# A two-layer conditioned decoder trunk on eight cores: another order of the first loads, key/value projection in plain float32, U ahead of ZV, and other places for the adaptive tiles

## The chip, the cores and the metric

One Trainium2 chip, eight cores. Each core computes 64 of the 512 rows, with the rows before them that it needs, and exchanges nothing with the others. The metric is the device time in microseconds (us) of the slowest core. MiB below is 1,048,576 bytes.

## The reference

For each of two layers, with D = 1024, 512 rows, 16 heads of 64 and 2 key/value heads:

```
mod = silu(c) @ ada_w[l] + ada_b[l]          # six vectors of 1024: sh1 sc1 g1 sh2 sc2 g2
h = rms_norm(x, norm1_w) * (1 + sc1) + sh1
q, k, v, z, gates = split(h @ w_in[l])       # z: u and v of the gMLP, 1024 each
y_attn = sliding_window_attention(rope(q), rope(k), v, sinks)      # window 128
u, zv = split(gelu(z));  y_sgu = u * (causal_mix(layer_norm(zv)) + b_s)
x += g1 * ((sig(ga) * (y_sgu @ proj_a) + sig(gb) * (y_attn @ proj_b)) @ w_out)
h2 = rms_norm(x, norm2_w) * (1 + sc2) + sh2
x += g2 * ((silu(causal_conv3(h2 @ w_gate)) * (h2 @ w_up)) @ w_down)     # 2816 wide
out = rms_norm(x, final_norm_w)
```

## The kernel before

**Blocks.** The weights come as one stream of 134 blocks, b = 0 to 133, of 1 MiB each (a slice of 256 output columns, 8 slices of 128 input rows; the third part of each D group has 6 slices). In each layer the order is KV, ZV0 to 3, U0 to 3, Q0 to 3, GA0 to 3 (each after a MIX), GB0 to 3, PA0 to 3, PB0 to 3, O0 to 3, then eleven pairs G and UP, then D in twelve parts. So in layer 0 KV is b = 0, O3 is b = 32, and the first blocks of the feed-forward net are b = 33, 34 and 35. `schedule()` writes the order out; every engine walks through the same list of users, and SyncE (SP) issues the loads in block order (L516 to L544), each as soon as the block that held its buffer is done (`w_done`). At first there are five buffers, so block b is issued when block b - 5 is done. From UP10 of layer 0 on there are more, and at most fifteen; three of these lie in the memory of the adaptive tiles and come free after the last of them.

**Rows.** Layer 0 works on 324 rows for keys and ZV and on 196 for the rest; layer 1 on 194 and 66.

**Precision.** `plain` (L648) multiplies in float32: each matmul stands in the trace as two rows. `HALVED` names the kinds that run instead with the weights split in a high and a low float32r part: ScalarE writes the high part (`hi`, L793, three blocks ahead), VectorE the low one (`lo`, L970, two blocks ahead). ScalarE calls `hi` for the block ahead before it takes up the result of the block before, and waits there for the load.

**Adaptive tiles.** `mod` is computed on VectorE: 96 tiles of 128 outputs (0.5 MiB each), each a dot with silu(c), 1.15 us from one to the next. Sixteen (`first_dots`: sc1 and sh1 of layer 0) are loaded ahead of everything, with x after the fourth. The other 80 stand in SP's queue among the weights, with a ring of six buffers (L533: a load waits until the dot six before it is done); `ADA_DOTS` says how many dots belong to which block, and VectorE makes them in `lo(b)`.

**Start.** silu(c), positions, constants and columns are loaded with DMAs, the first two as broadcasts to 128 partitions. After the sixteenth dot `norm` writes eight slices of h, each with its high part (ScalarE L844), its plain copy (L845) and its low part (VectorE L1052). Block 0 is loaded behind the sixteen tiles, split, and multiplied in three passes (L725, L726, L731).

**LayerNorm of ZV.** The Sqrt (L859) stands in U0; `layer_norm` in U1 to U3. LN0 (1 MiB) is issued ahead of U0's weights, MIXB and MIXW (1.27 MiB) ahead of Q0's.

Of the kernel before, what the change touches and what calls it, by code (L numbers as in the profile page):

```python
# [55 lines left out]
def rows_of(n):  # L56
# [11 lines left out]
C_FREQ = C_IDENT + P  # L68
C_SIGN, C_ROT, C_VALID = C_FREQ + 1, C_FREQ + 2, C_FREQ + 3
# [47 lines left out]
def schedule():  # L117
# [131 lines left out]
def trunk_kernel(nc, x, positions, consts, cols, cond, weights, ada0, ada, sinks, ln, mixw, mixb, out):  # L249
    users, blocks, tiles = schedule()  # L250
    by_name = {(u.kind, u.l, u.i): u for u in users if u.kind != "ADA"}
    ada_users = {u.i: u for u in users if u.kind == "ADA"}
# [30 lines left out]
    for l in range(DEPTH):  # L283
        o[0] = mixers
        HF.append(at(f"HF{l}", [P, DT, NM[l]], F32))
        after_h = o[0]
        YS.append(at(f"YS{l}", [P, DT, NM[l]], F32))
        if l == 0:
# [13 lines left out]
        o[0] = max(o[0], values + 4 * len(KEY_ROWS[l]) * SGU)  # L302
        assert (mixers + 4 * FT * 2 * NO[l] if halved(l, "D") else after_h + 4 * FT * NO[l]) <= o[0]
# [9 lines left out]
    assert o[0] - shared >= DT * ADA_FIRST * D * 4  # L313
    ANGLE = place("ANGLE", [P, 3, COLS_X], F32, o[0])
# [1157 lines left out]
```

## Time and profile before

| | |
|---|---|
| device time, three runs | 684.85, 687.31, 690.99 us; median 687.31 us |
| the profiled execution | 685.53 us, span of its slowest core 683.7 us |
| spans of the eight cores | 672.8 to 683.7 us, clock 0.941 to 0.954 |
| busy share: TensorE, VectorE, ScalarE | 85%, 60%, 34% |
| read from HBM by this core | 196.18 MB, mean 287 GB/s |
| the chain that ended last | PE 77%, DMA 7%, issue 7%, DVE 4%, SP's queue 3%, ACT 2% |

All times below are of core 1, from its first instruction. "Idle before <- X" names what an instruction waited for last. PEclk is the granted TensorE clock, 1.00 being 2.4 GHz and 0.50 being 1.2 GHz.

### The profile page before, as it was taken

How to read it: one execution, taken by the hardware profiler on the slowest of the kernel's cores; microseconds unless marked ns; L12 is line 12 of the kernel's file. 1: busy time of each engine (PE TensorE's matmuls, PEld its weight loads, DVE VectorE, ACT ScalarE, POOL GpSimd, SP SyncE). 2: the span in 40 equal slices, each digit the busy share in tenths (PEclk: the TensorE clock that was granted, in tenths of full speed). 3: DMA queues.
4: the chain of work that ended last, by engine and by line, in shares of the span. 5: the costliest groups of instructions: out<-in, count | busy, mean ns of one | idle time of the engine just before them, and what ended most of it. 6: DMA issues, size and time to landing. Idle time of an engine off the chain costs nothing.

```text
span 683.7 us, 14604 instructions; the slowest of 8 cores (672.8 to 683.7 us)
## 1 busy us (share of the span) xinstructions
PE 580.5 (85%) x6220; PEld 550.5 (81%) x6220; DVE 411.1 (60%) x907; ACT 229.7 (34%) x481; POOL 14.4 (2%) x30
## 2 busy tenths in 40 slices
PE   0319999999999999599999989959979767698695
PEld 0219999988889999499999989959957667687695
DVE  2788747788768554889888699876244301322112
ACT  1437121134322001486776463374212300132211
POOL 0000000021000000000000000000001000000000
PEclk9959999999999999799999989979999988799999
DMA  8999999988899999456777999999599999899940
GB/s 237 318 336 313 330 289 342 327 274 248 249 331 336 341 325 331 169 193 248 265 250 237 278 344 339 329 339 339 209 320 331 336 359 318 287 268 330 344 171 16
DMA packets 36096, 197.38 MB, mean 289 GB/s; under 512 B 5056, under 2 KB 5440, under 8 KB 19520
## 3 DMA queue, kind: packets, MB, share of 16 engines
q1 hardware_dynamic: 35600, 195.89, 86.1%
q8 instruction: 49, 0.80, 0.5%
q10 hardware_dynamic: 432, 0.56, 0.4%
q14 instruction: 15, 0.12, 0.1%
HBM read 196.18 MB, written 0.26 MB: 287 GB/s over the span
## 4 chain that ended last, share of the span: by engine, by line
PE 77%; DMA 7%; issue 7%; DVE 4%; SPq 3%; ACT 2%; ACTq 0%; DVEq 0%
PE PS L660 33%; PE PS L640 14%; DMA WS<-weights 7%; PE PS L641 6%; PE PS L678 6%; SPq L515 3%; PE PS L744 3%; PE PS L745 3%; PE PS L586 3%; PE PS L746 3%; PE PS L613 2%; PE PS L757 2%; PE PS L597 1%; DVE WL L976 1%; PE PS L731 1%
## 5 line engine op out<-in xcount | busy, mean ns | idle before, releaser
L660 PE MATMUL PS<-HF,WS 128*64 128x66 f32 (+1 forms) x2240 | 154.3, 256 | 14.7 <-issue 12.6
L660 PEld LDWEIGHTS PS<-HF,WS 128*64 128x64 f32 (+1 forms) x2240 | 145.5, 157 | 25.9 <-issue 23.9
L802 ACT ACTIVATE WH<-WS 128x2048 fp32r<-128x2048 f32 (+1 forms) x44 | 82.3, 1874 | 92.8 <-DMA WS<-weights 92.7
L986 DVE CUSTOM_DVE_ANT_0 ADA<-ADA,COND 128x1024 f32<-128x1024 f32 x80 | 95.5, 1219 | 29.3 <-DMA ADA<-ada 29.0
L640 PE MATMUL PS<-H,WH 128*128 128x392 f32 x352 | 104.0, 367 | 4.2 <-DVE H L1050 4.2
L976 DVE TENSOR_TENSOR WL<-WS,WH 128x2048 fp32r<-128x2048 f32 (+1 forms) x44 | 98.1, 2236 | 0.1
L641 PE MATMUL PS<-H,WL 128*128 128x196 f32 x352 | 89.5, 254 | 0.0
L640 PEld LDWEIGHTS PS<-H,WH 128*128 128x128 f32 x352 | 67.0, 190 | 4.7 <-issue 4.6
L641 PEld LDWEIGHTS PS<-H,WL 128*128 128x128 f32 x352 | 68.2, 194 | 0.0
L640 PE MATMUL PS<-FF,WH 128*128 128x388 f32 x176 | 53.7, 376 | 2.7 <-issue 2.7
L895 ACT ACTIVATE SM<-SM,NMX 128x257 f32<-128x257 f32 (+2 forms) x48 | 22.4, 468 | 90.7 <-DVE NMX L1253 90.7
L1204 DVE SCALAR_TENSOR_TENSOR CV<-PS,COL,CV 128x194 f32<-128x194 f32 (+1 forms) x88 | 24.9, 345 | 35.3 <-ACT CV L874 35.3
L641 PE MATMUL PS<-FF,WL 128*128 128x194 f32 x176 | 45.5, 258 | 0.0
L744 PE MATMUL PS<-WH,H 128*128 128x256 f32 (+2 forms) x160 | 45.0, 281 | 0.0
L745 PE MATMUL PS<-WL,H 128*128 128x256 f32 (+2 forms) x160 | 44.9, 281 | 0.0
L746 PE MATMUL PS<-WH,H 128*128 128x256 f32 (+2 forms) x160 | 44.9, 280 | 0.0
L640 PEld LDWEIGHTS PS<-FF,WH 128*128 128x128 f32 x176 | 34.7, 197 | 2.9 <-issue 2.9
L660 PE MATMUL PS<-YS,WS 128*64 128x66 f32 (+1 forms) x384 | 32.6, 273 | 4.1 <-issue 4.1
L641 PEld LDWEIGHTS PS<-FF,WL 128*128 128x128 f32 x176 | 35.2, 200 | 0.0
L660 PEld LDWEIGHTS PS<-YS,WS 128*64 128x64 f32 (+1 forms) x384 | 30.8, 169 | 5.2 <-issue 4.9
L660 PE MATMUL PS<-YA,WS 128*64 128x66 f32 (+1 forms) x384 | 31.2, 272 | 4.2 <-issue 4.2
L660 PEld LDWEIGHTS PS<-YA,WS 128*64 128x64 f32 (+1 forms) x384 | 30.7, 169 | 4.5 <-issue 4.5
(131 smaller groups left out, 789.5 us busy)
## 6 DMA issues: line engine op xcount, KB each, us to landing
WS<-weights SPq DMA_DIRECT2D x126, 1024.0 KB, 11.9
ADA<-ada SPq DMA_DIRECT2D x96, 512.0 KB, 12.5
WS<-weights SPq DMA_DIRECT2D x8, 768.0 KB, 14.4
LN<-ln SPq DMA_DIRECT2D x2, 1024.0 KB, 15.3
X<-x SPq DMA_DIRECT2D x1, 1296.0 KB, 16.2
MIXW<-mixw SPq DMA_DIRECT2D x2, 512.0 KB, 14.6
MIXB<-mixb SPq DMA_DIRECT2D x1, 784.0 KB, 12.1
CST<-consts SPq DMA_DIRECT2D x1, 768.0 KB, 29.1
```

The costliest lines, as they stand in the source:

```text
L640: mm(dst, WH[:, w, k, wc], x2, start=done + k == 0, stop=False)
L641: ins = mm(dst[:, 0, :], WL[w_slot[b]][:, k, wc], x2[:, 0, :], start=False, stop=last)
L660: ins = mm(PS[p0:p0 + width, 2 * u.slot + j, 0:n], WS[w_slot[b]][:, k, c:c + width], src[:, done + k, c0:c0 + n], start=done + k == 0, sto ...
L678: ins = mm(PS[h * OWN:(h + 1) * OWN, 2 * u.slot, 0:P], src[:, done + k, c0:c0 + OWN], WS[w_slot[b]][:, k, h * P:(h + 1) * P], start=done + ...
L744: mm(dst, xh, WH[:, w, k, :], start=k == 0, stop=False)
L745: mm(dst, xh, WL[w_slot[b]][:, k, :], start=False, stop=False)
L746: ins = mm(dst, xl, WH[:, w, k, :], start=False, stop=k == DT - 1)
L802: A(WH[:, piece(b), 0:kt], WS[w_slot[b]][:, 0:kt], ACT.Copy).then_inc(w_hi, 1)
L895: ins = A(c, c, ACT.Exp, bias=NMX[0:q, n % 2, h:h + 1], accum_out=DEN[0:q, n % 2, h:h + 1])
L976: v.tensor_tensor(WL[w_slot[b]][:, 0:kt], WS[w_slot[b]][:, 0:kt], WH[:, piece(b), 0:kt], ALU.subtract).then_inc(w_lo, 1)
L986: v.tensor_tensor_reduce(tile, tile, COND[:], 1.0, 0.0, ALU.mult, ALU.add, accum_out=ADA_SUM[:, n:n + 1]).then_inc(ada_sum, 1)
L1204: ins = v.scalar_tensor_tensor(c, result(u)[:, a, tap:tap + NO[l]], w, c, ALU.mult, ALU.add)
```

## The change

The columns of sc1 and sh1 arrive in pairs, one of each per slice of h, with x after the second pair and block 0 after the fifth. c and positions come as one row and are spread by matmuls against a row of ones; of the constants and columns only small parts come first, the rest behind U3's weights. Slices of h are written once, in float32, by ScalarE; KV is no longer halved, runs slice by slice, and the high and low parts of h are made after it. U stands ahead of ZV, the LayerNorm goes to Q0 to Q2 and its Sqrt to Q0; LN0, MIXB and MIXW are issued ahead of GA0's weights. `ADA_DOTS` is another: up to O3 it has 71 dots where it had 63, and none in D. YA, GA, MIXB0 and LN0 move into the memory of H. There are fifteen buffers for weights in the end, as before.

```diff
-HALVED = (("KV", "ZV", "G", "UP", "D"), ("KV", "ZV"))
-ADA_DOTS = {"ZV": (2, 3, 3, 3), "U": (1,) * 4, "Q": (1,) * 4, "GA": (3,) * 4, "GB": (3,) * 4, "PA": (3, 2, 3, 2),
-            "PB": (1, 2, 1, 2), "O": (1,) * 4, "UP": (0, 1) * 5 + (0,)}
-ADA_DOTS_DOWN = (2, 1, 1)
+HALVED = (("ZV", "G", "UP", "D"), ("ZV",))
+ADA_DOTS = {"U": (0, 1, 1, 1), "ZV": (4,) * 4, "GA": (4,) * 4, "GB": (4, 3, 4, 3), "PA": (3,) * 4,
+            "PB": (2,) * 4, "O": (1, 1, 0, 0), "UP": (1,) * 9 + (0,) * 2}
...
-        for kind in ("ZV", "U", "Q"):
+        for kind in ("U", "ZV", "Q"):
...
+        YA.append(place(f"YA{l}", [P, DT, NM[l]], F32, h_at))
+        GA.append(place(f"GA{l}", [P, DT, NM[l]], F32, h_at + 2 * one))
         if l == 0:
-            LN.append(place(f"LN{l}", [P, 2, SGU], F32, o[0]))
-        YA.append(at(f"YA{l}", [P, DT, NM[l]], F32))
-        GA.append(at(f"GA{l}", [P, DT, NM[l]], F32))
-        if l == 0:
-            MIXB.append(at(f"MIXB{l}", [P, GROUPS, NM[l]], F32))
+            MIXB.append(place(f"MIXB{l}", [P, GROUPS, NM[l]], F32, h_at + one))
+            LN.append(place(f"LN{l}", [P, 2, SGU], F32, h_at + 2 * one))
...
-            sp.dma_start(COND[:], cond.to_broadcast([P, D])).then_inc(cond_in, 16)
-            for n, j in enumerate(first_dots):
-                if n == DT // 2:
...
+            sp.dma_start(CROW[0:1, :], cond).then_inc(cond_in, 16)
+            for k in range(DT):
+                for j in (SC1 * DT + k, SH1 * DT + k):
+                    sp.dma_start(ADA0[j][:], ada0[j]).then_inc(ada0_in[j], 16)
+                if k == 1:
                     sp.dma_start(X[:], x).then_inc(x_in, 16)
-                sp.dma_start(ADA0[:, j, :], ada0[j]).then_inc(ada0_in[j], 16)
+                if k == DT // 2:
+                    load_weights(0)
+                    sp.dma_start(CST[:, 0:C_VALID], consts[:, 0:C_VALID]).then_inc(const_in, 16)
             for b, (l, kind, i, kt) in enumerate(blocks):
-                if (l, kind, i) == (0, "U", 0):
-                    sp.wait_ge(mod_ready, ADA_FIRST)
+                if b == 0:
+                    continue
+                if (l, kind, i) == (0, "GA", 0):
+                    sp.wait_ge(w_done, first_b[0, "ZV", 3] + 1)
                     sp.dma_start(LN[0][:], ln[0:1].to_broadcast([P, 2, SGU])).then_inc(ln_in, 16)
-                if (l, kind, i) == (0, "Q", 0):
                     sp.dma_start(MIXB[0][:], mixb[0:1, :, 0:NM[0]].to_broadcast([P, GROUPS, NM[0]])).then_inc(mix_in, 16)
                     sp.dma_start(MIXW[:], mixw[0]).then_inc(mix_in, 16)
...
-                if b == first_b[0, "ZV", 3]:
-                    sp.dma_start(CST[:, C_MASK:], consts[:, C_MASK:]).then_inc(masks_in, 16)
+                load_weights(b)
+                if b == first_b[0, "U", 3]:
+                    sp.dma_start(COL[:, V_N2:], cols[:, V_N2:]).then_inc(rest_in, 16)
+                    sp.dma_start(CST[:, C_VALID:], consts[:, C_VALID:]).then_inc(masks_in, 16)
                     sp.dma_start(SINK[:].rearrange("p l t h -> p (l t h)"), sinks.to_broadcast([P, DEPTH * HEADS])).then_inc(sinks_in, 16)
...
-                width = HD if u.l else P
+                width = P if n > P else HD
...
+            pe.wait_ge(pos_row, 1)
+            mm(PS[:, 6, 0:COLS_X], ONES[0:1, :], POSF[0:1, :], start=True, stop=True).then_inc(pos_spread, 1)
+            pe.wait_ge(cond_in, 16)
+            for a in range(2):
+                ins = mm(PS[:, 4 + a, :], ONES[0:1, :], CROW[0:1, a * 512:(a + 1) * 512], start=True, stop=True)
+            ins.then_inc(cond_spread, 1)
...
+                    plain(u, HF[l], 0, NI[l], lambda k: pe.wait_ge(h_plain, DT * l + k + 1), before)
                 elif u.kind == "ZV":
                     b = u.blocks[0]
                     w = piece(b)
                     wait_lo(pe, b)
+                    if i == 0:
+                        pe.wait_ge(h_ready, 2 * DT * l + DT)
...
-                    wait_mod(act, 6 * l + 3 * (i % 2))
+                    if i % 2 == 0:
+                        if i:
+                            wait_mod(act, 6 * l + SH1)
+                        for k in range(DT):
+                            if not i:
+                                act.wait_ge(ada0_sum, 2 * k + 2)
+                                act.wait_ge(wsc_ready, k + 1)
+                            act.wait_ge(xn_ready, DT * l + k + 1)
+                            A(HF[l][:, k], HF[l][:, k], ACT.Identity, bias=mod_cols(l, SH1)[:, k:k + 1],
+                              scale=WSC[:, k:k + 1]).then_inc(h_plain, 1)
+                    else:
+                        for k in range(DT):
+                            act.wait_ge(h_pre, k + 1)
+                            A(H[l][:, k, 0, c0 - IN0[l]:], HF[l][:, k, c0 - IN0[l]:], ACT.Copy).then_inc(h_hi, 1)
+                elif u.kind == "KV":
                     for k in range(DT):
...
+                        act.wait_ge(h_plain, DT * l + k + 1)
+                        A(H[l][:, k, 0, :], HF[l][:, k], ACT.Copy).then_inc(h_hi, 1)
...
-                    if i == 0:
-                        act.wait_ge(ln_var, l + 1)
-                        A(SD[:], MV[:, :, 1], ACT.Sqrt, bias=EPSC[:, 0:1]).then_inc(ln_root, 1)
+                elif u.kind == "Q" and i == 0:
+                    act.wait_ge(ln_var, l + 1)
+                    A(SD[:], MV[:, :, 1], ACT.Sqrt, bias=EPSC[:, 0:1]).then_inc(ln_root, 1)
...
+                l, c0 = u.l, norm_start(u.i)
+                tile = HF[l][:, k, c0 - IN0[l]:]
+                if u.i % 2:
+                    v.scalar_tensor_tensor(tile, X[:, k, c0:], WSC[:, k:k + 1], RMS[:, 0:COLS_X - c0],
+                                           ALU.mult, ALU.mult).then_inc(nt_scaled, 1)
+                else:
+                    v.tensor_tensor(tile, X[:, k, c0:], RMS[:, 0:COLS_X - c0], ALU.mult).then_inc(xn_ready, 1)
...
+                        dve.wait_ge(h_hi, 2 * DT * l + k + 1)
+                        v.tensor_tensor(H[l][:, k, 1, :], HF[l][:, k], H[l][:, k, 0, :], ALU.subtract).then_inc(h_ready, 1)
...
+                        dve.wait_ge(ln_root, l + 1)
+                        link(v.reciprocal(RSV[:], SD[:]))
+                        dve.wait_ge(ln_in, 16 * (l + 1))
+                    if i < len(KEY_ROWS[l]):
+                        layer_norm(l, i)
...
+                for n in range(*{DT // 2: (0, 4), DT // 2 + 1: (4, 6), DT // 2 + 2: (6, 8)}.get(k, (0, 0))):
+                    norm_tile(users[1], n)
+                for j, total in ((SC1 * DT + k, ADA_SUM[:, SC1 * DT + k:SC1 * DT + k + 1]), (SH1 * DT + k, mod_cols(0, SH1)[:, k:k + 1])):
+                    dve.wait_ge(ada0_in[j], 16)
+                    v.tensor_tensor_reduce(ADA0[j][:], ADA0[j][:], COND[:], 1.0, COL[:, V_ADAB + j:V_ADAB + j + 1],
+                                           ALU.mult, ALU.add, accum_out=total).then_inc(ada0_sum, 1)
+                dve.wait_ge(ada0_sum, 2 * k + 1)
+                v.scalar_tensor_tensor(WSC[:, k:k + 1], ADA_SUM[:, SC1 * DT + k:SC1 * DT + k + 1], 1.0, column(0, V_N1 + k),
+                                       ALU.add, ALU.mult).then_inc(wsc_ready, 1)
```

## Rows read from the trace of the kernel before

**Rows 1.** DMA queues and issues: out<-in, queue, count, KB each, us from issue to landing.

```profile
COND<-cond SPq DMA_DIRECT2D x1, 512.0 KB, 7.7
...
CST<-consts ACTq DMA_DIRECT2D x1, 227.5 KB, 12.4
POS<-positions ACTq DMA_DIRECT2D x1, 162.0 KB, 7.9
COL<-cols ACTq DMA_DIRECT2D x1, 156.0 KB, 13.6
```

**Rows 2.** Timeline: start, us, engine, line, out<-in, [idle before <-releaser]. The start.

```profile
30.25 1.23 DVE L1291 CUSTOM_DVE_ANT_0 ADA<-ADA,COND 128x1024 f32<-128x1024 f32 x1 [0.45 <-DMA ADA<-ada]
...
35.67 1.22 DVE L1291 CUSTOM_DVE_ANT_0 ADA<-ADA,COND 128x1024 f32<-128x1024 f32 x1 [0.34 <-DMA ADA<-ada]
...
36.82 2.17 DVE L1101 RECIPROCAL RMS<-RMS 128x324 f32<-128x324 f32 x1
...
45.60 1.91 ACT L802 ACTIVATE WH<-WS 128x2048 fp32r<-128x2048 f32 x1 [13.91 <-DMA WS<-weights]
...
48.77 0.61 PE L725 MATMUL PS<-H,WH 128*128 128x324 f32 x1 [18.99 <-DVE H L1052]
...
58.96 0.28 PE L744 MATMUL PS<-WH,H 128*128 128x256 f32 x1
```

**Rows 3.** Windows: from:to, us, busy of PE, PEld, DVE, ACT, POOL, PEclk, DMA share, GB/s.

```profile
50.00:54.00 4.00, 4.00 (x20) 4.00 (x19) 4.00 (x10) 4.00 (x11) 0.00 (x0) 0.63 1.01 341
93.00:137.00 44.00, 44.00 (x261) 42.64 (x260) 28.21 (x67) 9.15 (x19) 2.29 (x4) 1.00 0.99 324
137.00:188.00 51.00, 51.00 (x362) 44.89 (x361) 41.49 (x127) 18.08 (x73) 6.86 (x12) 1.00 0.84 256
188.00:277.00 89.00, 89.00 (x568) 85.36 (x567) 54.73 (x129) 14.94 (x45) 0.00 (x0) 1.00 0.99 333
290.00:390.00 100.00, 100.00 (x685) 99.91 (x684) 86.39 (x121) 63.97 (x83) 1.63 (x2) 0.99 0.72 241
390.00:448.00 58.00, 55.26 (x364) 55.06 (x363) 50.66 (x67) 29.70 (x29) 0.00 (x0) 0.94 1.00 337
448.00:452.00 4.00, 1.20 (x8) 0.90 (x7) 4.00 (x6) 1.91 (x1) 0.00 (x0) 1.00 1.01 317
```

**Rows 4.** Timeline of SP's queue: loads issued when ZV3, Q3 and GA3 were done.

```profile
93.42 0.33 SPq L540 DMA_DIRECT2D WS<-weights  x1
...
138.69 0.58 SPq L540 DMA_DIRECT2D WS<-weights  x1
...
182.31 0.43 SPq L540 DMA_DIRECT2D WS<-weights  x1
```

**Rows 5.** The chain that ended last: start, us, what. U0 to Q1.

```profile
93.39 31.84 PE PS L660 x192
```

**Rows 6.** Timeline of VectorE: a half of a layer_norm, and Q0's rotation.

```profile
114.87 1.28 DVE L1222 SCALAR_TENSOR_TENSOR VT<-VT,RSV,LN 68x1024 f32<-68x1024 f32 x1
...
119.98 0.59 DVE L1075 STREAM_SHUFFLE TMP<-PS 128x392 f32<-128x392 f32 x1
```

**Rows 7.** Timeline from 255 us: end of the mixers of layer 0.

```profile
256.08 21.39 PE L660 MATMUL PS<-M,WS 128*128 128x196 f32 x128
...
278.06 1.91 ACT L802 ACTIVATE WH<-WS 128x2048 fp32r<-128x2048 f32 x1 [2.29 <-DMA WS<-weights]
...
281.03 0.75 DVE L1190 SCALAR_TENSOR_TENSOR X<-PS,MOD,X 128x196 f32<-128x196 f32 x2
```

**Rows 8.** The chain again, from D's end to ZV0 of layer 1.

```profile
448.69 2.29 DVE WL L976
...
458.19 0.50 PE PS L725
...
465.85 0.14 PE PS L744
```

**Rows 9.** Timeline of ScalarE, layer 1.

```profile
491.11 1.28 ACT L859 ACT_TABLE_LOAD   x1
```

More of the change, by code:

```diff
@@ L72 @@
 C_END = C_MIX + MIXES * P
-V_ADAB, V_N1, V_N2, V_CW, V_CB = 0, 6 * DT, 7 * DT, 8 * DT, 8 * DT + CONV * FT
-V_LAYER = V_CB + FT
-V_FN = DEPTH * V_LAYER
+V_FREQ, V_SIGN, V_ROT, V_ADAB = range(4)
+V_N1, V_N2, V_CW = (V_ADAB + n * DT for n in (6, 7, 8))
+V_CB = V_CW + CONV * FT
+V_LAYER = V_CB + FT - V_ADAB
+V_FN = V_ADAB + DEPTH * V_LAYER
 V_END_COLS = V_FN + DT
@@ L128, in add @@
             dots = 0
-            if l == 0 and kind == "D" and i < 3:
-                dots = ADA_DOTS_DOWN[n]
-            elif l == 0 and kind in ADA_DOTS:
+            if l == 0 and kind in ADA_DOTS:
                 dots = ADA_DOTS[kind][i]
@@ L301, in trunk_kernel @@
         VT.append(place(f"VT{l}", [P, len(KEY_ROWS[l]), SGU], F32, values))
[L302 to L303 removed]
+        o[0] = max(o[0], values + 4 * len(KEY_ROWS[l]) * SGU,
+                   mixers + 4 * FT * 2 * NO[l] if halved(l, "D") else after_h + 4 * FT * NO[l])
         if l == 0:
@@ L312, in trunk_kernel @@
     MWM = at("MWM", [P, 4, 2, CHUNK], F32)
-    assert o[0] - shared >= DT * ADA_FIRST * D * 4
-    ANGLE = place("ANGLE", [P, 3, COLS_X], F32, o[0])
+    in_h = 4 * DT * 2 * NI[0] // (4 * D)
+    ADA0 = [place(f"ADA0{j}", [P, D], F32, h_at + 4 * D * j if j < in_h else mixers + 4 * DT * NI[0] + 4 * D * (j - in_h))
+            for j in range(ADA_FIRST * DT)]
+    assert mixers + 4 * DT * NI[0] + 4 * D * (ADA_FIRST * DT - in_h) <= o[0] + 4 * DT * NM0
     CV = place("CV", [P, 2, 2, NO[0]], F32, o[0])
@@ L761, in _ @@
                 elif u.kind in ("U", "Q", "GA", "GB"):
-                    if u.kind == "U" and i == 0:
-                        pe.wait_ge(h_plain, DT * (l + 1))
-                    plain(u, HF[l], 0, NM[l], never, before)
+                    plain(u, HF[l], MAIN0[l] - IN0[l], NM[l], never, before)
                 elif u.kind == "PA":
@@ L773, in _ @@
                 elif turned(u) and u.kind == "UP":
-                    by_rows(u, HF[l], OUT0[l] - MAIN0[l], never, before)
+                    by_rows(u, HF[l], OUT0[l] - IN0[l], never, before)
                 elif turned(u):
@@ L1016, in norm_ahead @@
                 weight = COL[:, u.l * V_LAYER + (V_N2 if second else V_N1):][:, 0:DT]
+                if u.i == 1:
+                    dve.wait_ge(rest_in, 16)
                 link(v.scalar_tensor_tensor(WSC[:], mod_cols(u.l, 3 * second + 1), 1.0, weight, ALU.add, ALU.mult))
-                if not u.i:
-                    for k in range(3):
-                        norm_tile(u, k)
             def norm(u):
@@ L1379, in core_constants, with rotation_columns @@
     return c
+def rotation_columns():
+    inv = (np.float32(THETA) ** (-np.arange(0, ROT, 2, dtype=np.float32) / np.float32(ROT))).astype(np.float32)
+    d = np.arange(P) % HD
+    freq = np.where(d < ROT, inv[d % (ROT // 2)], 0.0)
+    sign = np.where(d < ROT // 2, -1.0, np.where(d < ROT, 1.0, 0.0))
+    return np.stack([freq, sign, np.where(d < ROT, -2.0, 0.0)], axis=1).astype(np.float32)
 def by_column(a):
```

177 lines of the change are left out of this document (62 added, 115 removed).

## The prediction

> **What bounds the kernel now.** I read the windows by stage first [rows 3]. TensorE is busy for 44.00 of 44 us, 51.00 of 51 and 89.00 of 89 from 93 to 277 us, and 100 of 100 from 290 to 390. So from its first matmul to O3, and in the feed-forward net of layer 0, TensorE's work sets the pace. The same rows show the transfers right behind it: DMA share 0.99 from 93 to 137 and from 188 to 277, at 324 and 333 GB/s. Only from 137 to 188 is there slack (share 0.84, 256 GB/s): 51 x (1 - 256/333) = 11.8 us of it. Then I read the timeline at the two places where TensorE stands still. At the start [rows 2] block 0 lands at 45.60, the first matmul of KV is at 48.77 and the first of ZV0 at 58.96. At the end of the mixers [rows 7] O3 ends at 256.08 + 21.39 = 277.5 us, but the last pair of x is updated only at 281.03. The reason is ScalarE's row: it gets block 35 at 278.06 (`hi`, three blocks ahead, after 2.29 us of waiting for the load), and the squares that VectorE adds before it takes up O3 stand behind it. So the second norm of layer 0 starts 281.03 - 278.06 = 3.0 us after block 35 has landed, whatever TensorE does. The same again in D [rows 8]: TensorE's last matmul ends at 448 + 1.20 = 449.2 [rows 3], VectorE is still in a `lo` (448.69, 2.29 us) and x follows at 450.98. KV of layer 1 is at 458.19 and ZV0 at 465.85.
>
> The profiled execution took 685.53 us, the median of the runs is 687.31, 1.8 above. I work out differences on the profile's clock and take them off the median.
>
> **The start.** The sixteen tiles, x and block 0 come first in both kernels. What leaves that stretch is the broadcast of c (512 KB), that of the positions (162), most of the constants (227.5, of which 64 stay) and most of the columns (156, of which 30 stay) [rows 1]: 963 KB, 0.94 MiB. Tiles land there at a pace that the dots show: the 9th dot starts at 30.25 and the 12th at 35.67, after 3 tiles, 5.42 us; 1.81 us a tile, 3.6 us a MiB [rows 2]. 0.94 x 3.6 = 3.4, and 3.0 at the mean pace of the stream (below); I take 3.2, so that the last of the group lands at 42.4 instead of 45.6. It is now the pair of slice 7. VectorE is about as late: from the fourth pair at 28 us on it has a reciprocal (2.17 [rows 2]), eight products of 324 columns (0.45 each, an estimate: the shuffle of 392 took 0.59 [rows 6]; 3.6), eight dots at 1.15 (9.2) and four small scale columns (0.25, 1.0), in all 16.0, to 44.2. ScalarE writes slice 7 (0.55, an estimate; the first slice's high and low part together took the 1.3 from 45.60 + 1.91 to 48.77), TensorE multiplies it with two matmuls. A float32 row of 196 columns takes 31.84/192 = 0.166 us [rows 5], so 324 columns take 0.274, and a matmul of two rows 0.55 at 2.4 GHz or 1.10 at 1.2 GHz. KV ends at 44.2 + 0.55 + 2.2 = 47.0. U0 follows at once; its block has been the next in the queue (42.4 + 3.2 = 45.6). In the kernel before KV was done at 58.96. That is 12.0 us earlier. But U0 starts at 1.2 GHz (in the kernel before KV itself did: its first row took 0.61 us, and the granted clock was still 0.63 on average from 50 to 54 [rows 2, 3]); I charge 2 us. **TensorE is 10.0 us ahead.** Were its clock up already it would be 12; were the tiles no faster than before, 6.8. The spreads by matmul (five rows of up to 512 columns, under 3 us) lie where TensorE has nothing else; they wait for single rows of 4 KB and less, which I take to land before the first tile is whole. The first split (1.91 on ScalarE) and the third pass of KV go; the high and low parts of h (8 x 0.55 on ScalarE, as many on VectorE) now lie under U0 and U1, 11 us of TensorE's work, and are wanted by ZV0 only.
>
> The columns' rows become 236 bytes. By the Trainium skill (DMA: Bandwidth & Descriptors, Specifications) a transfer under 512 bytes is not at line rate; for 30 KB I leave it out.
>
> **LayerNorm in Q.** U's 21.2 us and ZV's (58.96 to 93.42 [rows 2, 4], 34.5) change places, so Q0 ends at 93.42 + 21.2 + 5.3 - 10.0 = 109.9. LN0 is now issued behind block 12. In the queue after the start group there are then 12 blocks, 1.0 MiB of constants, 19 tiles (9.5) and LN0 itself (1): 23.5 MiB. At 3.175 us a MiB (below) it lands at 42.4 + 74.7 = 117.1. VectorE has rotated Q0 by 112.1 and waits 5.0 us. Behind it on VectorE stand the layer_norm (2 x 1.28), Q1's rotation (0.59 + 3 x 0.55), the next layer_norm and the first mask and maximum (about 1.2): 117.1 + 2.6 + 2.2 + 2.6 + 1.2 = 125.7 [rows 6]. TensorE wants the latter for its third scores, ahead of Q3, at 109.9 + 5.3 + 6.6 = 121.8 (Q2 with its first two scores, 5.3 and an estimated 1.3). It loses 3.9, with what follows 4. So on TensorE's own path O3 ends at 277.5 - 10.0 + 4 = 271.5.
>
> **The tiles moved ahead.** Up to block 35 the kernel before has, behind block 0: 35 blocks, 0.77 MiB of masks and sinks, LN0, MIXB and MIXW 2.27, and 63 tiles, 31.5; 69.5 MiB. It takes from 45.60 to 278.06 [rows 2, 7], 232.5 us, less the slack of 11.8: 220.7/69.5 = 3.175 us a MiB. The changed kernel has 35 blocks, 1.03, 2.27 and 71 tiles, 35.5; 73.8 MiB. The ring lets the tiles of GA go out while weights are still queued, 3 MiB to each 10.9 us of TensorE there ((182.31 - 138.69)/4 [rows 4]), which is 9.5 us of transfers, but there is a backlog: block 18 is the 36.8th MiB and lands at 42.4 + 116.8 = 159.2, and its buffer is free when GA0 is done, near 138.7 - 6.0 + 10.9 = 143.6. I take it that the queue never runs dry. Block 35 then lands at 42.4 + 73.8 x 3.175 = 276.7, which is **1.4 us earlier**, and the second norm follows 3.0 later, as now, since its wait is the same. This is the main step: the 10.0 us won at the start are TensorE's, and of them the queue keeps little: 4.3 MiB of transfers take back 13.7, the slack returns 11.8, and the earlier end of the start group 3.2. TensorE's own 271.5 is hidden under it, and so is LayerNorm's stall. Bounds: with the rate of 390 to 448 us, 337 GB/s [rows 3], or 3.11 us a MiB, block 35 lands at 272; with the 324 of 93 to 137, or 3.24, at 281.5.
>
> **Feed-forward of layer 0.** TensorE is busy throughout [rows 3]. It has nine dots there where it had five, 4 x 1.15 = 4.6 us on a VectorE with 86.39 of 100 busy. Nothing. D loses its twelve tiles. TensorE is busy in D for 55.26 of 58 us, and the gap is one, so that transfers were hidden there: nothing again. At D's end there is no more `hi` and `lo` for the next three blocks, since KV and U are plain. x is updated at 449.2 and not at 450.98: **1.7 us**.
>
> **KV of layer 1** starts as soon as a slice is scaled: 0.4 us less than a tile, high part and low part. It has 32 rows of 194 columns (width 128 by the new rule in `plain`), 0.164 us each at 2.4 GHz, 5.3 in all, and 2 more for a start at 1.2 GHz as in layer 0: 7.3 us, where 458.19 to 465.85 is 7.7 [rows 8]. Together 0.8; I take **1.0 us**.
>
> **Layer 1's order.** `lo` of ZV0's block lies under U. Between ZV3 and MIX0 now stand four blocks and not eight. Over them lie the Sqrt's table load, 1.28 [rows 9], two layer_norms at 2.6 and two rotations (under 2.2 each [rows 6]; the tiles have a third of the columns, so about 1.3): 9.1 us on VectorE. TensorE has four Q blocks, by columns 66/196 x 5.3 = 1.8 each, and the scores between them, 8 us or more. I charge **+1.0**; nothing (all under the scores) and 4 (with the larger rotations and the wait for Q0) are its bounds. On the table load there is a rule: by the Trainium skill (ScalarE: Activation LUTs, What ACT_TABLE_LOAD costs) a switch costs 2.66 us with its drain, while the row shows 1.28 and the activation right behind it. By the page this step would cost 1.4 more.
>
> **Sum.** -1.4 - 1.7 - 1.0 + 1.0 = -3.1 us; 687.31 - 3.1 = **684.2 us**. A measurement here can tell about 1%, 6.9 us, from no change.
>
> **Rivals.** *A, TensorE's path decides, because the queue is faster.* With a deeper backlog it may run at 337 GB/s or above [rows 3]. At 3.11 us a MiB block 35 lands at 271.9, and O3 ends at 271.5. x is then updated at 274.9 or a little earlier, 6.1 to 8 us ahead of 281.03; with the other steps (-1.7 in all) -8 to -10: 678. For it speaks that the row at 390 us is the same mix of tiles and weights; against it that 59 us of the stream pass at 324. The Trainium skill (DMA: Bandwidth & Descriptors, Specifications) puts the limit of HBM for one core at about 358 GB/s; at that TensorE's path would decide by far. No stretch of rows 3 comes near it.
>
> *B, the slack is not recovered.* SP's queue is one line: a tile waits in it for the dot six before, and the weights stand behind it. VectorE makes the dots four at a time, behind masks and layer_norms. If the queue runs dry by 11.8 us, as before, block 35 lands at 288.5, and the sum is -3.1 + 11.8 = +8.7: 696. It is slower by 1% from 10 us of dryness on. Against it speaks the backlog.
>
> *C, VectorE's wait for LN0 or for tiles holds up the attention for more.* It starts to count when TensorE's path passes 276.7, that is with 5 us more than the 4 charged; a stall of 12 gives +3 more: 687.
>
> *D, the gain of the start stays.* If the second norm didn't wait for block 35, -10 + 4 - 1.7 = -7.7, as in A.
>
> **Chances.** My forecast, 681 to 687: 0.50. A with D, 674 to 681: 0.25. C, to 691: 0.14. B, above 691: 0.11. Faster by over 1% (below 680.4) is nearly all of A, 0.26; slower (above 694.2) most of B, 0.09; within 1%, 0.65. The range goes from 676 to 692.
>
> **What would show it.** The first row of U0 near 47 us. LN0's wait on VectorE near 113 to 117, and a gap of TensorE near 122. ScalarE's `hi` of block 35 near 276.7; if it is at 272, A. DMA share near 0.99 from 137 to 188; if it is below 0.9, B. x of D right behind the last matmul. I am wrong if the order of the queue or its rate differs from what I took, since the sum hangs on 234 us of transfers: 1% of it is 2.3 us.

## The result and the profile after

Beside each other the changed kernel ran in 713.35 us (median; 700.10 to 714.14 in 8 executions) and the kernel before in 684.94 us. The ratio is 1.0235, 95% interval 1.0195 to 1.0275; it is not that of the medians, since it leaves out executions more than 1.5% above the fastest or with one die slower than the other at a lower clock, and of the changed kernel's only two remain (700.10 and 702.47 us). It is **slower**, clear of the noise, though the interval leaves open whether by 2%; the forecast was 684.2 us with a range of 676 to 692.

Two things are mixed in this number, and only the second was among the rivals. Every core of the changed kernel had a mean granted clock of 0.925 or less there, also in those two executions (0.909 to 0.920), where the kernel before has 0.941 to 0.954 in its profile. The same kernel ran again on two chips. On one it stood at 715.45 us, with such clocks. On the other it had executions at full clock and a ratio of **1.0059 (1.0010 to 1.0108)**. There three of its executions have all eight cores at 0.94 or more, at 691.30, 692.12 and 694.06 us, and five of the kernel before, at 687.00 to 688.77. So what the program itself costs is about 4 us, on that chip; the rest comes with the clock.

First the clock. In the first profile, two windows of core 0 and then two of core 7 (columns as in [rows 3]):

```profile
core 0: 697.6 us, clock 0.916
core 7: 711.7 us, clock 0.876
```

```profile
188.00:277.00 89.00, 80.14 (x492) 75.60 (x489) 53.86 (x123) 10.21 (x39) 0.00 (x0) 0.96 1.00 334
300.00:400.00 100.00, 100.00 (x601) 100.00 (x601) 83.98 (x111) 62.57 (x77) 0.00 (x0) 0.81 0.68 240
...
130.00:290.00 160.00, 160.00 (x884) 147.58 (x883) 105.94 (x272) 29.01 (x113) 6.80 (x12) 0.81 0.90 290
320.00:470.00 150.00, 150.00 (x903) 150.00 (x901) 115.84 (x145) 83.72 (x98) 2.37 (x2) 0.81 0.89 261
```

In 100 us of the feed-forward net core 0 makes 601 matmuls at 0.81 where core 1 of the kernel before made 685 at 0.99 [rows 3]: 12% fewer. Cores 6 and 7 have two such stretches and a span of 711.5 and 711.7, cores 0 and 1 one and 697.6 and 696.4.

The rest is read from an execution at full clock of the same kernel (e13), core 1, whose span is 687.3 us. First the windows that answer to [rows 3]:

```profile
93.00:137.00 44.00, 34.09 (x202) 31.45 (x201) 31.45 (x74) 6.11 (x16) 3.89 (x4) 0.88 1.00 326
137.00:188.00 51.00, 50.18 (x352) 43.37 (x351) 43.94 (x131) 17.97 (x73) 6.82 (x12) 1.00 0.82 246
188.00:277.00 89.00, 78.98 (x480) 73.83 (x480) 55.19 (x125) 10.12 (x39) 0.00 (x0) 0.96 1.00 329
301.00:408.00 107.00, 105.79 (x705) 103.55 (x704) 96.52 (x139) 69.42 (x89) 0.90 (x2) 0.99 0.82 260
408.00:459.00 51.00, 51.00 (x355) 50.81 (x354) 31.34 (x37) 21.05 (x21) 0.00 (x0) 1.00 0.90 309
```

TensorE was busy for all of the first three windows. Now it stands still for 10 us in the first and for 10 in the third, and the transfers still have their pause from 137 to 188, 246 GB/s where 256 were.

The timeline of TensorE and VectorE at the start (to [rows 2]) and where Q and the LayerNorm are (to [rows 6]):

```profile
29.33 9.31 PE L664 MATMUL PS<-HF,WS 128*128 128x324 f32 x24 [4.73 <-DMA WS<-weights]
...
43.77 0.01 DVE L1072 LOAD_MASK_SELECT TMP<-PS  x1 [2.27 <-PE PS L664]
...
101.70 1.23 DVE L989 CUSTOM_DVE_ANT_0 ADA<-ADA,COND 128x1024 f32<-128x1024 f32 x1 [2.50 <-DMA ADA<-ada]
...
107.73 1.07 DVE L1128 BATCH_NORM_STATS2 BN<-VT 128x6 f32<-128x256 f32 x3
...
117.50 1.28 DVE L1219 SCALAR_TENSOR_TENSOR VT<-VT,MV,LN 128x1024 f32<-128x1024 f32 x1 [5.69 <-DMA LN<-ln]
...
121.21 3.35 PE L590 MATMUL PS<-KP,QF 128*128 128x512 f32 x4 [9.91 <-DVE QF L1076]
```

KV is done at 43.77. But ZV3, which TensorE ends at 100.7, has its statistics only at 107.73, behind four dots that wait for tiles; then VectorE waits 5.69 us for LN0, and TensorE 9.91 us for Q1's rotation. Behind the gap the four matmuls take 3.35 us; in e2, which has no gap there, they take 1.68.

The end of the mixers (to [rows 7]):

```profile
267.27 1.59 PE L664 MATMUL PS<-M,WS 128*128 128x196 f32 x8 [1.78 <-DVE M L1173]
...
269.63 1.23 DVE L989 CUSTOM_DVE_ANT_0 ADA<-ADA,COND 128x1024 f32<-128x1024 f32 x1 [2.42 <-DMA ADA<-ada]
...
273.44 19.13 PE L664 MATMUL PS<-M,WS 128*128 128x196 f32 x104 [4.57 <-DVE M L1173]
...
289.12 1.92 ACT L794 ACTIVATE WH<-WS 128x2048 fp32r<-128x2048 f32 x1
...
293.85 0.75 DVE L1188 SCALAR_TENSOR_TENSOR X<-PS,MOD,X 128x196 f32<-128x196 f32 x2
```

Block 35 is split from 289.12 on, 11 us later than before. TensorE in O waits for M, since the dots that VectorE makes between the products of PB wait for their tiles. O3 ends at 273.44 + 19.13 = 292.6. So TensorE's own path is now as late as the queue: on core 1 the last x (293.85) stands behind the squares and a `lo` on VectorE, and on cores 3 and 4 it waits for TensorE.

Core 1 at the borders of the stages, from the timelines:

| start of, us | before | changed (e13) | difference |
|---|---|---|---|
| first block after KV | 58.96 | 43.8 | -15.2 |
| MIX0 | 139.2 | 138.0 | -1.2 |
| G0 | 288.3 | 300.7 | +12.4 |
| D | 395.1 | 408.0 | +12.9 |
| end of D | 448.8 | 459.1 | +10.3 |
| KV, layer 1 | 458.2 | 465.6 | +7.4 |
| MIX0, layer 1 | 513.2 | 516.8 | +3.6 |
| end | 683.7 | 687.3 | +3.6 |

### The profile page after: what moved, and what is told of

The parts are those of the page before. It is cut to its first block, busy times and chain, and to the rows that moved or that the text cites. A ratio compares the mean times of both kernels' runs of the same rounds, so it can differ in the third digit from the quotient of the medians.

```text
span 711.7 us, 14550 instructions; the slowest of 8 cores (690.1 to 711.7 us)
## 1 busy us (share of the span) xinstructions
PE 631.0 (89%) x6194; PEld 590.2 (83%) x6194; DVE 408.3 (57%) x910; ACT 225.7 (32%) x478; POOL 17.3 (2%) x30
## 4 chain that ended last, share of the span: by engine, by line
PE 79%; DMA 8%; issue 5%; DVE 4%; ACT 2%; SPq 1%; ACTq 0%; DVEq 0%
PE PS L664 32%; PE PS L644 17%; PE PS L645 8%; PE PS L682 6%; DMA ADA<-ada 3%; PE PS L590 3%; PE PS L738 3%; DMA WS<-weights 3%; PE PS L740 3%; PE PS L739 3%; DMA LN<-ln 2%; PE PS L617 2%; PE PS L751 2%; PE PS L601 1%; DVE ADA L1289 1%
## 5 line engine op out<-in xcount | busy, mean ns | idle before, releaser
L664 PEld LDWEIGHTS PS<-HF,WS 128*64 128x64 f32 (+1 forms) x2304 | 168.1, 160 | 40.4 <-issue 28.0
L664 PE MATMUL PS<-HF,WS 128*64 128x66 f32 (+3 forms) x2304 | 182.3, 264 | 21.8 <-issue 8.8
L644 PE MATMUL PS<-H,WH 128*128 128x392 f32 x352 | 118.1, 404 | 4.5 <-DVE H L1054 4.4
L979 DVE TENSOR_TENSOR WL<-WS,WH 128x2048 fp32r<-128x2048 f32 (+1 forms) x42 | 93.6, 2233 | 10.5 <-ACT WH L794 10.5
L645 PE MATMUL PS<-H,WL 128*128 128x196 f32 x352 | 95.5, 271 | 0.0
L644 PEld LDWEIGHTS PS<-H,WH 128*128 128x128 f32 x352 | 76.2, 216 | 5.0 <-issue 4.7
L645 PEld LDWEIGHTS PS<-H,WL 128*128 128x128 f32 x352 | 78.6, 223 | 0.0
L664 PE MATMUL PS<-YS,WS 128*64 128x66 f32 (+1 forms) x384 | 37.4, 289 | 7.6 <-issue 7.6
L1188 DVE SCALAR_TENSOR_TENSOR X<-PS,MOD,X 128x194 f32<-128x194 f32 (+3 forms) x40 | 12.4, 360 | 54.4 <-PE PS L645 24.2
L664 PEld LDWEIGHTS PS<-YS,WS 128*64 128x64 f32 (+1 forms) x384 | 35.2, 179 | 9.0 <-issue 8.9
## 6 DMA issues: line engine op xcount, KB each, us to landing
WS<-weights SPq DMA_DIRECT2D x8, 768.0 KB, 14.2
MIXW<-mixw SPq DMA_DIRECT2D x2, 512.0 KB, 15.2
```

The lines of the kernel that those rows point to most:

```text
L644: mm(dst, WH[:, w, k, wc], x2, start=done + k == 0, stop=False)
L645: ins = mm(dst[:, 0, :], WL[w_slot[b]][:, k, wc], x2[:, 0, :], start=False, stop=last)
L664: ins = mm(PS[p0:p0 + width, 2 * u.slot + j, 0:n], WS[w_slot[b]][:, k, c:c + width], src[:, done + k, c0:c0 + n], start=done + k == 0, sto ...
L979: v.tensor_tensor(WL[w_slot[b]][:, 0:kt], WS[w_slot[b]][:, 0:kt], WH[:, piece(b), 0:kt], ALU.subtract).then_inc(w_lo, 1)
```

## The experiments

Four groups, each of one chip, beside the kernel before on that chip. "Block 35" is where its load lands, on core 1. Where a number is of one trace, it is one execution.

**First group: which part costs the time.** e1 gives LN0 memory of its own and loads it early.

```diff
+                if (l, kind, i) == (0, "Q", 0):
+                    sp.wait_ge(ada0_sum, ADA_FIRST * DT)
+                    sp.dma_start(LN[0][:], ln[0:1].to_broadcast([P, 2, SGU])).then_inc(ln_in, 16)
                 if (l, kind, i) == (0, "GA", 0):
                     sp.wait_ge(w_done, first_b[0, "ZV", 3] + 1)
-                    sp.dma_start(LN[0][:], ln[0:1].to_broadcast([P, 2, SGU])).then_inc(ln_in, 16)
```

> The changed kernel with one edit: LN0 gets memory of its own and is issued ahead of Q0's weights instead of GA0's, so that the row at which VectorE waits for it (L1219, from 113.9 us, landed 14.5 us after its issue at 99.3 on core 0) goes. Theory 1, the wait and the queue behind it cost the time: TensorE's idle time of 7.8 us ahead of Q2 goes, and with it the 7 to 10 us at half clock behind it, so SP's queue is fed earlier and block 35 lands 6 to 10 us earlier than in the changed kernel (282 on core 0). 700 becomes 691 to 695. Theory 2, the 0.81 stretches of the granted clock cost it: the mean clock stays at 0.915 where the kernel before has 0.948, and at most 4 us are won, 697 to 701. Theory 3, the gaps do not matter because block 35 is late for lack of transfers between 130 and 190 us: no change, within 2 us of the changed kernel.

Measured: 697.35 us, 1.0105 (1.0060 to 1.0150). VectorE's timeline has no wait for LN0 any more, and the gap is still there:

```profile
106.34 1.23 DVE L990 CUSTOM_DVE_ANT_0 ADA<-ADA,COND 128x1024 f32<-128x1024 f32 x1 [2.88 <-DMA ADA<-ada]
...
112.15 1.07 DVE L1129 BATCH_NORM_STATS2 BN<-VT 128x6 f32<-128x256 f32 x3
...
119.97 3.35 PE L591 MATMUL PS<-KP,QF 128*128 128x512 f32 x4 [9.10 <-DVE QF L1077]
```

The dots stand ahead of ZV3's statistics, and these are now at 112.15 and not at 107.73; that the megabyte moved ahead makes the tiles behind it later is the likely reason. Block 35 lands at 287.2. Theory 1 falls. Theory 3 fits: block 35 is within 2 us of e13's, though the changed kernel itself did not run on this chip. Theory 2 named the clock: only one core of the profile was at 0.925, the others at 0.940 to 0.959, so the clock is no fixed part of the time.

e2 spreads the tiles as the kernel before does (63 up to O3, 12 in D).

```diff
-ADA_DOTS = {"U": (0, 1, 1, 1), "ZV": (4,) * 4, "GA": (4,) * 4, "GB": (4, 3, 4, 3), "PA": (3,) * 4,
-            "PB": (2,) * 4, "O": (1, 1, 0, 0), "UP": (1,) * 9 + (0,) * 2}
+ADA_DOTS = {"ZV": (2, 3, 3, 3), "U": (1,) * 4, "Q": (1,) * 4, "GA": (3,) * 4, "GB": (3,) * 4, "PA": (3, 2, 3, 2),
+            "PB": (1, 2, 1, 2), "O": (1,) * 4, "UP": (0, 1) * 5 + (0,)}
+ADA_DOTS_DOWN = (2, 1, 1)
```

> The changed kernel with the tiles spread as in the kernel before (3 to a GA block, 63 up to O3, 12 in D) in place of 4 to a block and 71. Theory 1, SP's queue runs dry behind its waits for the ring of tiles and the eight extra tiles (4 MiB, at 3.18 us a MiB 12.7 us) then stand ahead of block 35: block 35 lands 8 to 12 us earlier, at 270 to 274 on core 0, and the time is 688 to 692. Theory 2, the stretches at a granted clock of 0.81 set the time: block 35 lands earlier but TensorE's path from there on stays slow, mean clock 0.915, time 695 or more.

Measured: 684.88 us, **0.9925 (0.9899 to 0.9951)**, 3 us less than theory 1 allowed. Block 35 lands at 275.1, 12 and 14 us earlier than in e1 and e13, and TensorE's gap ahead of Q2 is gone (3.77 us remain ahead of Q3). One edit turns the change into a gain. It holds two things, fewer tiles and another spread of them; the fourth group separates these.

e3 lets KV wait for block 4 (`wait_loaded(pe, 4)` ahead of KV of layer 0); e4 swaps U and ZV back (`for kind in ("ZV", "U", "Q")`).

> The changed kernel, but KV of layer 0 waits until block 4 has landed, which gives back the early start of TensorE (first matmul near 45 to 48 us instead of 33) and nothing else. Theory A, it is the early start that brings on the stretches at a granted clock of 0.81: they are gone, the mean clock is 0.945 or above as in the kernel before, and though TensorE starts some 13 us later the time is 688 to 694, lower than the changed kernel's 700. Theory B, the stretches come from what follows (order, tiles) or from chance: mean clock stays near 0.915, and as TensorE's start is hidden under the queue the time is 700 to 705.

> The changed kernel with ZV ahead of U again, everything else as changed (LayerNorm in Q, LN0 ahead of GA0's weights, 4 tiles to a block); the low parts of h are made ahead of K's rotation. ZV0 now waits for all high and low parts of h, about 5 to 7 us of TensorE at the start of each layer. Theory A, the order of U and ZV brings the stretches at 0.81: mean clock goes back to 0.945, time 690 to 696. Theory B, it does not: mean clock 0.915; LN0 is issued a stage before its use in both, but with ZV done 21 us earlier its wait on VectorE is the same, and the time is 700 to 708.

Measured: e3 704.93 us, 1.0213 (1.0151 to 1.0274); e4 725.78 us, 1.0531 (1.0482 to 1.0580). In both the mean clock of the profile is 0.92 to 0.95, which is what each theory A forecast, and the time is not: e3 has theory B's, and e4 is 18 us above the longest that was forecast. But on this chip e1 and e2 have such clocks too, with the early start and with U first, so that neither run says what brings the stretches. In e3 KV starts at 52.3 us, 23 later than in e13, and G0 at 305.5 (e13: 300.7): of a start that is 23 us later 5 arrive there. In e4 TensorE stands still for 14 to 15 us between KV and ZV0 (it waits for the parts of h) and for 10 to 13 us more ahead of Q2, from about 126 on. So U first is worth its place: it covers the splitting of h.

**Second group: the changed kernel again, and better variants.**

> The changed kernel once more, unedited, on the chip and beside the kernel before that the next three runs use too. Theory 1, the stretches at a granted clock of 0.81 belong to the changed kernel: they come back, mean clock 0.915 or less and 700 us or more. Theory 2, they belong to the chips it ran on (no edit of the first four runs had them, and those edits have nothing in common): mean clock near 0.945, and the time is that of the run with LN0 early, 693 to 700.

Measured: 715.45 us (711.85 to 726.16), and no ratio, as all executions had stretches at 0.81. In each of its six some core had a mean clock of 0.881 or less; in the 13 of the kernel before on this chip none was under 0.91. So on this chip theory 1 holds. Core 0:

```profile
40.00:199.00 159.00, 156.84 (x920) 146.02 (x921) 107.98 (x260) 41.53 (x116) 9.07 (x16) 0.81 0.87 285
313.00:448.00 135.00, 135.00 (x811) 135.00 (x811) 109.15 (x142) 79.45 (x96) 2.89 (x2) 0.81 0.78 265
```

e6 joins e1 and e2. e7 adds a line on ScalarE, and e8 moves six tiles to the UP blocks.

```diff
-                soon = last is not None and (last.kind in ("RMS", "NORM") or last.kind == "G" and last.l == 0)
+                soon = last is not None and (last.kind in ("RMS", "NORM") or (last.kind, last.l) == ("O", 0) or last.kind == "G" and last.l == 0)
...
-"PA": (3, 2, 3, 2),
-            "PB": (1, 2, 1, 2), "O": (1,) * 4, "UP": (0, 1) * 5 + (0,)}
+"PA": (2, 2, 2, 2),
+            "PB": (1, 1, 1, 1), "O": (1, 1, 0, 0), "UP": (1,) * 11}
```

> Both edits at once: the tiles of the kernel before (63 up to O3, 12 in D) and LN0 early. With the tiles alone O3 ended at 272.7 on core 1 but block 35 landed at 275.1. If block 35 sets the second norm, LN0 early moves only TensorE's own path (MIX0 from 134.4 to about 128) and the time stays within 2 us of the run with the tiles alone (0.9925 of before). If TensorE's path sets it, 5 us more are won: 0.985.

> As the run before, and ScalarE takes up the result of O ahead of the split of the block three ahead, so that the squares of the last pair do not wait for block 35's load. If that wait sets the second norm, G0 of layer 0 starts at O's end plus about 8 to 9 us or 3 to 4 us after block 33 has landed, that is 5 to 8 us earlier than with the tiles alone (285.3 on core 1), and the time falls by as much: 0.980 to 0.985. If the feed-forward net is then held up by its blocks 34 to 36 (same queue), nearly nothing is won: 0.990.

> As the run before, with 57 tiles up to O3 instead of 63: six move to the UP blocks of the feed-forward net. Block 35 lands 3 MiB, 9.5 us, earlier. If the transfers up to block 35 are what sets the time, G0 is earlier by what TensorE's path leaves, 3 to 8 us, and the ratio is 0.975 to 0.98. If VectorE becomes the bound in the feed-forward net (11 dots instead of 5, 7 us on an engine that is busy for 85 of 100), TensorE gets gaps there and the gain is given back: 0.99.

Measured: e6 0.9985 (0.9932 to 1.0037), with stretches at 0.81 in most executions, 679.12 us at best; e7 **0.9869 (0.9833 to 0.9905)**, 675.4 us at best; e8 no ratio, 689.91 us at best. G0 on core 1 starts at 285.3, 283.4, 280.3 and 281.0 in e2, e6, e7 and e8. So ScalarE's order gives 3 us, and from there on TensorE's path to O3 (272.2 in e7, and block 35 lands at 271.8) counts as much as the queue. What e6 gained by LN0 against e2 can't be told. Neither the 0.980 to 0.985 forecast for e7 nor the 0.975 to 0.98 for e8 was reached.

**Third group: does the early start bring the 0.81 stretches?** e9 is e7 again, e10 adds e3's wait, e11 has ZV first (LN0 ahead of U0), e12 is the kernel before with e7's line alone.

> The changed kernel with the tiles of before, LN0 early and the squares of O first, unedited since its first run, as the reference of this group on this chip. Where TensorE's clock stays at its full level it gave 675 to 678, 0.987 of before; in three of five executions some cores had stretches of about 160 us at a granted clock of 0.81. Theory 1, these belong to this family of kernels: some cores have them here too. Theory 2, they depend on the chip: here they may be missing, and then the ratio is 0.983 to 0.990.

> The kernel of the run before, but KV of layer 0 waits until block 4 has landed, so that TensorE starts at about 53 us instead of 29 to 33. Theory A, the early start brings the 0.81 stretches: they are as rare as in the kernel before. Theory B, they come with anything else: as many as in the run before. The time at full clock: TensorE's path to O3 is 19 us later, 272 + 19 less the gap ahead of Q2 (4 to 5), 286; block 35 lands then no earlier than 285: 10 to 14 us more than the run before.

> The kernel of the run before last with ZV ahead of U (LN0 ahead of U0's weights, the low parts of h ahead of K's rotation). ZV0 has to wait for all parts of h, 5 to 8 us, but LayerNorm has U's 21 us ahead of it. Theory A, the order of U and ZV brings the 0.81 stretches: they are as rare as in the kernel before. Theory B: as many as in the first run of this group. The time at full clock: the start is 6 to 14 us later, the gap ahead of Q2 (4 to 5 us) goes, block 35 is bound by its queue: within 5 us of the first run of this group.

> The kernel before with the squares of O first and nothing of the change. In it x of the last pair was updated at 281.03, 3.0 us after block 35 had landed, while O3 ended at 277.5. If that wait set the second norm, G0 moves from 288.3 to 284 or 285 on core 1 and the ratio is 0.994 to 0.996; if TensorE's next stage waits for its blocks instead, 1.000. No 0.81 stretches are expected in either case.

Measured: e9 0.9866 (0.9788 to 0.9944); e10 1.0084 (1.0044 to 1.0123), 15 us more than e9 (10 to 14 were forecast), block 35 at 288.5 where e9 has 272.1, so that the queue follows TensorE's start as well; e11 1.0166 (1.0113 to 1.0218), about 20 us more than e9 where 5 were allowed, since TensorE stands still from 43 to 60 ahead of ZV0; e12 0.9995 (0.9964 to 1.0026), although its G0 starts at 284.0 on core 1. So e7's line alone does not show in the time of the kernel before. A core with a mean clock under 0.90 was in 1 of 4, 3 of 10, 0 of 4 and 0 of 10 executions, and in 1 of 19 of the kernel before. For theory A of e10 this speaks badly: with a late start such cores are no rarer (3 of 10) than with the early one (1 of 4); but the numbers are small. Of e11 four executions say little. The profiles of all four have a stretch at 0.81 of 80 to 100 us near the end; in e12, where none was expected, it is from 598 to 678 us on core 2.

**Fourth group: the number of tiles, or their bunching?** All four on one chip. e13 is the changed kernel, e14 has its 71 tiles spread evenly, e15 has the 63 of before (and twelve in D, as before) bunched four to a block of ZV and GA, e16 is e8 again. The new lines of e14, then of e15:

```diff
+ADA_DOTS = {"U": (1,) * 4, "ZV": (3,) * 4, "Q": (2,) * 4, "GA": (3,) * 4, "GB": (3,) * 4, "PA": (3,) * 4,
+            "PB": (2,) * 4, "O": (1, 1, 1, 0), "UP": (1,) * 9 + (0,) * 2}
...
+ADA_DOTS = {"U": (0, 1, 1, 1), "ZV": (4,) * 4, "GA": (4,) * 4, "GB": (4, 3, 3, 3), "PA": (2,) * 4,
+            "PB": (1,) * 4, "O": (1, 1, 1, 0), "UP": (0, 1) * 5 + (0,)}
```

> The changed kernel, unedited, as the reference of this group. So far every execution of it had stretches of about 160 us at a granted clock of 0.81 on all or most cores, while the kernel with LN0 early, on another chip, had them in one of five and stood at 1.0105. If that difference was the chip's, some executions here are free of the stretches and stand at 690 to 697, 1.005 to 1.015 of before. If it is the kernel's own (LN0's wait), all executions show them and none is under 699.

> The changed kernel with as many tiles up to O3 as it has (71), but spread evenly: 3 to a block of ZV, GA, GB and PA, 2 to Q, 1 to U. Theory 1, the number of tiles is what makes block 35 late (8 tiles, 4 MiB, 12.7 us, and no slack recovered): it lands at 284 to 288 as in the changed kernel, ratio 1.01. Theory 2, bunching them on the blocks of ZV and GA makes SP's queue wait for the ring and run dry: block 35 lands at 276 to 280, ratio 0.995.

> The other half of that pair: 63 tiles up to O3 and 12 in D, as before the change, but bunched as the changed kernel has them, 4 to a block of ZV and GA. Theory 1 (number): block 35 lands at 272 to 278, ratio 0.99 to 0.995. Theory 2 (bunching): block 35 lands at 281 to 286, ratio 1.005 or more. Both halves late by 4 to 6 us would mean that each carries about half.

> 57 tiles up to O3, LN0 early and the squares of O first, unedited since its first run, where no execution was free of 0.81 stretches; cores without them had spans of 666 to 677. The profile had G0 at 278.5 on core 0 against 281 with 63 tiles, and TensorE's path is now what sets it. If the 2 to 3 us reach the end, the ratio is 0.982 to 0.985; if the six dots more in the feed-forward net take them back on VectorE, 0.986 as with 63.

| | tiles up to O3 | block 35 | ratio |
|---|---|---|---|
| e13 | 71, bunched | 289.1 | 1.0059 (1.0010 to 1.0108) |
| e14 | 71, even | 287.1 | 1.0026 (0.9969 to 1.0084) |
| e15 | 63, bunched | 275.7 | 0.9929 (0.9882 to 0.9976) |
| e16 | 57 | 267.7 | 0.9903 (0.9859 to 0.9948) |

It is the number. Eight tiles less move block 35 by 13.4 us (4 MiB at the prediction's 3.175 us are 12.7) and G0 by 13.7, to 287.0; the bunching moves block 35 by 2. e13 also shows the changed kernel free of the long stretches in some executions, as forecast for the case that they are the chip's. The window from 188 to 277 us of e15 shows TensorE busy again, where e13 had 78.98:

```profile
188.00:277.00 89.00, 87.89 (x560) 84.06 (x559) 50.56 (x120) 15.74 (x45) 0.00 (x0) 1.00 0.99 329
```

Of the six tiles fewer still in e16 nothing can be shown: 0.9903, where 0.982 to 0.986 was forecast. It overlaps e15's interval, though it has LN0 early and the squares of O first as well, and it is no less than the 0.9869 and 0.9866 of the same kernel with 63 tiles (e7 and e9, other chips).

## Why the prediction was wrong

**The step that failed is "I take it that the queue never runs dry".** From it came block 35 at 276.7; at full clock it landed at 289.1. The prediction's own rival B put it at 288.5, with the slack of 11.8 us not recovered, and the trace has that slack: a DMA share of 0.82 and 246 GB/s from 137 to 188. In those 51 us every wait of SP's queue is for a dot, in e13 and, at the same length, in the kernel before and in e15:

```profile
SPq L538 <- DVE ADA_SUM L989: 45.9, 15, 14.2
...
SPq L535 <- DVE ADA_SUM L986: 46.3, 15, 8.5
...
SPq L541 <- DVE ADA_SUM L992: 46.0, 16, 14.2
```

(In total, times, longest, us.) Most of e13's dryness is in the first 13 us, and behind it the transfers run at 272 to 292 GB/s:

```profile
137.00:150.00 13.00, 13.00 (x95) 11.28 (x94) 11.65 (x31) 5.22 (x21) 2.28 (x4) 1.00 0.42 142
```

VectorE makes no dot from 107.7 to 145.42: Q has none in the changed kernel, and rotations, halves of the LayerNorm and masks stand there. For 14.2 us of this time SP stands in front of a tile, with the weights queued behind it. From 150 on a block of GA and its four tiles are 3 MiB in 10.9 us of TensorE, an estimate of 289 GB/s from the prediction's own numbers, and 282 were measured: with a ring of six tiles the loads can't run further ahead than the dots. So the backlog that spoke against B was real in bytes and of no use.

The slack is lost with any number and any spread of the tiles: from 137 to 188 core 1 has 266 GB/s in e14, 259 in e15 and 270 in e2. That is why e15, with the 63 tiles of before, has block 35 at 275.7 and not at the 264.0 that the prediction's rate would give (276.7 - 12.7). The eight tiles then cost what they were forecast to cost (12.7 against 13.4 measured), and behind 188 the rate of transfers was as taken (329 GB/s). That a longer ring, or a queue of their own for the tiles, would recover the slack was not tried.

By the forecast G0 would have started at 286.9 (288.3 - 1.4), and it came at 300.7. Of the 13.8 us, 12.4 are block 35's; x followed it by 4.7 us and not by 3.0, which is 1.7 more, and 0.4 came back from x to G0. B's total of 696 was 4 to 5 too much all the same, as the later steps gained more.

**The start** was undersized: KV ended at 43.77 and not at 47.0, and TensorE was 15.2 us ahead and not 10.0. The 2 us charged to U0 for a half clock were not due, since KV had taken them (granted clock 0.50 from 29 to 34, 0.96 from 34 to 39): from 46.09 on 12 rows of U0 took 2.16 us, 0.18 each, about the 0.166 of full clock.

**LayerNorm's stall** was in the right place and too small: 9.9 us, and a half clock behind it, for 4. LN0 arrived as forecast (117.50; forecast 117.1). What was overlooked is that the four dots ahead of ZV3's statistics wait for tiles too, so that e1, without the wait for LN0, keeps the gap. With the tiles of before as well (e7) a gap of 5.5 us is left, ahead of Q3.

**O on TensorE's path** was forecast to end at 271.5, under the queue, and ended at 292.6. VectorE's dots between the products of PB wait for tiles and hold M. From MIX0 (138.0; the 6.0 us ahead that were forecast would be 133.2) to O3's end TensorE took 154.6 us where it took 138.3. That a late tile holds TensorE, by way of VectorE's order, was rival C, which had a stall of 12 us at +3. TensorE's path and the queue end so close together here (292.6 and 289.1) that this step added little to the time.

**Feed-forward net, D, layer 1.** The net costs 0.5 us more, as good as the nothing forecast. D took 51.1 us instead of 53.7, where nothing was forecast. It has no dots, and its transfers are less dense (0.90 instead of 1.00); which of the two did it was not tested. From the end of D to KV 2.9 us were won (forecast 1.7), and from there to MIX0 3.8 (forecast -1.0 for KV and +1.0 for the order, so nothing). In sum 9.3 of the 12.9 us come back, where 1.7 were forecast. In size the structural error is 3.6 us against -3.1, on one core.

**The clock** stood in no step, and it is what carried the time out of the range: 1.0059 of 687.31 is 691.4, just inside 676 to 692. The forecast took TensorE at full clock wherever it had no gap; in the first comparison this was wrong for about 150 us or more on every core of the profile, and it makes the larger part of the 28 us between the medians. The stretches depend on the chip: the changed kernel has them in all executions of the first comparison and in all six of e5, but in three of the ten of e13 all cores are at 0.94 or more. That they depend on the kernel too is shown on e5's chip only (a core under 0.90 in six of six against none of 13). On e13's chip it is three of ten against four of 31 of the kernel before. Which part of the change makes them more frequent stays open: with the late start of e10 they were no rarer, and the other parts were not tried on the same chip often enough.

## What to carry to other kernels

Where transfers and the matrix engine are both near their limit, first count what each edit adds ahead of the last byte that a stage needs: four megabytes moved ahead cost 13 us, and a lead of 15 us at the start didn't outweigh them. A backlog is no reserve if each load waits for a consumer that stands in another engine's order. The same start with the tiles left where they were, LN0 early and the squares of O first, ran at 0.987 of the kernel before.

## What was unexpected in the hardware

A third level of the granted clock, 0.81 of 2.4 GHz, beside 0.50 and 1.00, for stretches of about 160 us, with a half clock in between where TensorE has a gap, or of 100 us and less near the end. In every profile here they come for neighbours together (0 and 1, 2 and 3, 4 and 5, 6 and 7, mostly within 4 us) and not for a die: in e14 cores 2 to 5, two of each die, have one from about 155 to 312 us, when the other four have none. (One execution of e1 has a whole die, cores 4 to 7, at a mean of 0.80 to 0.82.) They are tied to no single stage. In the first profile they begin at about 37, 127, 283, 291 and 318 us, and in those of e5, e6 and e8 again near 40, 130 and 290; why there is not known. By the Trainium skill (TensorE: Matmul & The Clock Gate, Seeing it yourself) a peak-current limit takes a die to 13/16 of the clock; the level agrees with the rows, the pairs differ from it. One such stretch costs 14 to 18 us: in the first profile cores 6 and 7 with two have 14 to 15 us more than cores 0 and 1 with one.

That the clock explains the time also holds inside a run. In e8 core 6 has a stretch and core 0 none. Core 6:

```profile
290.00:450.00 160.00, 160.00 (x963) 160.00 (x962) 136.44 (x183) 85.43 (x100) 1.51 (x2) 0.81 0.85 283
```

Core 6's span is 688.1 us, core 0's 670.1, 18 less; in e16, the same kernel, core 6 has no stretch and 669.7 us.
